# Sixteen one-column sums, in a row or one by one between 512-column products

**Trace summary.** How to read it: one execution, slowest core, us unless ns; L and a number is a source line. 1 busy time by engine, 2 the same in 40 slices (tenths; PEclk the granted TensorE clock), 3 DMA queues, 4 the chain that set the end, 5 groups by cost and what they waited for, 6 DMA issues and landing times.

```text
span 3432.2 us, 44159 instructions
## 1 busy us (share of the span) xinstructions
PE 3379.9 (98%) x15792; PEld 2785.6 (81%) x15792; DVE 2015.7 (59%) x3202; ACT 1436.9 (42%) x2515; POOL 1579.8 (46%) x829
## 2 busy tenths in 40 slices
PE   9999999999999999999999999999999999999998
PEld 8877887888888778878888887888888887888887
DVE  5775666112367656751223675769865676759953
ACT  3256743332333567442323456333333447333332
POOL 3447454444434574544443642445543641435543
PEclk9999999999999999999999999999999999999999
DMA  4311123222332111322343221532344221532322
GB/s 173 110 57 44 38 88 115 98 98 98 109 108 99 50 44 46 112 102 98 115 142 118 69 87 60 180 123 105 134 140 138 69 87 56 184 120 100 134 98 99
DMA packets 96890, 346.65 MB, mean 101 GB/s; under 512 B 12640, under 2 KB 13408, under 8 KB 96096
## 3 DMA queue, kind: packets, MB, share of 16 engines
q1 hardware_dynamic: 96736, 344.62, 28.9%
HBM read 338.15 MB, written 6.29 MB: 100 GB/s over the span
## 4 chain that ended last, share of the span: by engine, by line
PE 85%; DVE 8%; ACT 5%; issue 2%; ACTq 0%; DVEq 0%
PE ps L392 43%; PE ps L817 15%; PE ps L1426 4%; PE ps L550 4%; ACT arena L1299 3%; PE ps L403 3%; DVE split L1270 2%; PE ps L1709 2%; PE ps L1206 1%; PE ps L789 1%; PE ps L1919 1%; DVE ps L1262 1%; PE ps L805 1%; PE ps L1229 1%; PE ps L461 1%
## 5 line engine op out<-in xcount | busy, mean ns | idle before, releaser
L315 POOL TENSOR_TENSOR weights_lo<-arena,weights_hi 128x1024 fp32r<-128x1024 f32 x462 | 1169.4, 2532 | 1450.0 <-ACT weights_hi L285 1349.0
L285 ACT ACTIVATE weights_hi<-arena 128x1024 fp32r<-128x1024 f32 x490 | 516.8, 1055 | 609.0 <-PE ps L817 354.9
L392 PE MATMUL ps<-moving_hi,weights_hi 128*128 128x512 f32 x2144 | 536.3, 392 | 3.3 <-ACTq L278 1.8
L392 PE MATMUL ps<-moving_lo,weights_hi 128*128 128x512 f32 x2144 | 531.2, 390 | 0.0
L392 PE MATMUL ps<-moving_hi,weights_lo 128*128 128x512 f32 x2144 | 530.0, 389 | 0.0
L392 PEld LDWEIGHTS ps<-moving_hi,weights_hi 128*128 128x128 f32 x2144 | 399.8, 188 | 89.8 <-ACT weights_hi L285 4.0
L392 PEld LDWEIGHTS ps<-moving_hi,weights_lo 128*128 128x128 f32 x2144 | 402.2, 188 | 82.9
L392 PEld LDWEIGHTS ps<-moving_lo,weights_hi 128*128 128x128 f32 x2144 | 401.1, 188 | 83.8 <-issue 1.0
L336 DVE TENSOR_TENSOR moving_lo<-arena,moving_hi 128x512 fp32r<-128x512 f32 x196 | 204.5, 1094 | 224.0 <-ACT moving_hi L331 223.9
L534 POOL TENSOR_TENSOR weights_lo<-arena,weights_hi 128x512 fp32r<-128x512 f32 x80 | 104.9, 1321 | 274.2 <-ACT weights_hi L285 193.4
L1299 ACT ACTIVATE arena<-ps,arena 128x512 f32<-128x512 f32 (+1 forms) x320 | 165.9, 525 | 121.7 <-DVE arena L1262 121.5
(11 more groups left out here) (396 smaller groups left out, 5436.6 us busy)
## 6 DMA issues: line engine op xcount, KB each, us to landing
arena<-wstream SPq DMA_DIRECT2D x532, 512.0 KB, 3.3
arena<-modw SPq DMA_DIRECT2D x64, 512.0 KB, 3.9
arena<-modw_first SPq DMA_DIRECT2D x32, 512.0 KB, 4.1
layer_input<-arena SPq DMA_DIRECT2D x2, 2048.0 KB, 10.2
arena<-layer_input SPq DMA_DIRECT2D x2, 2048.0 KB, 8.1
arena<-xT SPq DMA_DIRECT2D x4, 512.0 KB, 5.6
outT<-arena SPq DMA_DIRECT2D x8, 256.0 KB, 2.1
arena<-con SPq DMA_DIRECT2D x1, 1285.0 KB, 10.5
```

The lines of the kernel that those rows point to most:

```text
L285: m.nc.scalar.activation(m.w_hi[:, (base + j) % 2, :], slab(m, base + at), ACT.Copy).then_inc(hi_ready, 1)
L315: m.nc.gpsimd.tensor_tensor(m.w_lo[:, n, :], slab(m, base + (j if at is None else at)), m.w_hi[:, n, :].bitcast(F32), ALU.subtract)\
L392: mm = m.nc.tensor.matmul(bank, unit_tile(w, k), a[:, k, :], start=(p == 0 and k == 0), stop=(p == 2 and k == KD - 1))
```

**Starting point.**

| what | before |
|---|---|
| median of three runs | 3432.82 us |
| the profiled execution: its own time, equal to its span | 3432.2 us |
| TensorE busy with products | 3379.9 us (98% of the span) |
| VectorE, ScalarE, GpSimd busy | 2015.7, 1436.9, 1579.8 us |
| VectorE, bias and gain in the first layer (L2869, L2873) | 2228.50 to 2228.93 us |
| share of the chain that ended last: TensorE, VectorE, ScalarE | 85%, 8%, 5% |
| first layer of the second stack: start of the sums, start of chunk 2 | 2224.05, 2234.71 us |
| second layer: start of the sums, start of chunk 2 | 2997.72, 3009.99 us |
| VectorE makes the eight `moving_lo` tiles, first layer | 2221.45 to 2228.57 us |
| the same, second layer | 2995.15 to 3002.28 us |

**Task.**

```python
def second_block(x, c, positions, mod_w, ..., w_out, w_up, conv_w, conv_b, w_down, final_g):
    for l in range(DEPTH):                              # DEPTH = 2, D_MODEL = 1024, SEQ = 512
        mod = c @ mod_w[l] + mod_b[l]                   # 6 * 1024 numbers for the whole sequence
        sh1, sc1, g1, sh2, sc2, g2 = [m[:, None, :] for m in jnp.split(mod, 6, axis=-1)]
        h = _rmsnorm(x, norm1_g[l]) * (1.0 + sc1) + sh1
        x = x + g1 * _mixer(h, positions, w_in[l], ..., w_out[l])
        h = _rmsnorm(x, norm2_g[l]) * (1.0 + sc2) + sh2
        x = x + g2 * _conv_ffn(h, w_up[l], conv_w[l], conv_b[l], w_down[l])
    return _rmsnorm(x, final_g)

def _mixer(h, positions, w_in, forget_bias, w_branch_a, w_branch_b, w_out):
    ...
    y_a = o_a.reshape(B, S, W_SPARSE) @ w_branch_a
    ...
    y_b = o_b.reshape(B, S, W_FOX) @ w_branch_b
    ...
    return (g_a * y_a + g_b * y_b) @ w_out              # "the merge", then "the output projection"
```

**Patch.** The sixteen sums of parts 2 and 4 are no longer issued together after chunk 1's high by high products. One is issued after each of chunk 1's eight high by low products, and one after each of its eight low by high products. The wait for VectorE's accumulators and for the free bank stands before the first of them. The semaphore on which VectorE's `dve_end` waits is raised by the last of them, which now stands behind the last product of chunk 1. Nothing changes in the programs of the other engines, and the number of instructions of TensorE stays the same.

```diff
--- before.py
+++ after.py
@@ -393,7 +393,7 @@
     return mm
 
 
-def first_products(pe, m, banks, hi_ready, lo_ready, src_hi, src_lo, chunk_done, after=After(), middle=None, lag=0, later=None):
+def first_products(pe, m, banks, hi_ready, lo_ready, src_hi, src_lo, chunk_done, after=After(), beside=None, lag=0, later=None):
 
 
     a_hi, a_lo = m.a_hi, m.a_lo
@@ -435,20 +435,24 @@
         take(pe, after.freed(1))
     for n, k in enumerate(order):
         product(1, m.w_hi, a_hi, k, start=(n == 0))
-    if middle:
-        middle(pe)
     for n, k in enumerate(order):
         pe.wait_ge(src_lo, n + 1)
         mm = product(0, m.w_hi, a_lo, k, stop=(n == KD - 1))
     mm.then_inc(chunk_done, 1)
-    for k in order:
+    for n, k in enumerate(order):
         product(1, m.w_hi, a_lo, k)
+        if beside:
+            beside(pe, n)
     if later:
         later(pe)
     pe.wait_ge(lo_ready, 2)
     for n, k in enumerate(order):
+        if beside and n:
+            beside(pe, KD - 1 + n)
         mm = product(1, m.w_lo, a_hi, k, stop=(n == KD - 1))
     mm.then_inc(chunk_done, 1)
+    if beside:
+        beside(pe, 2 * KD - 1)
 
 
 def last_products(pe, m, j, count, bank, hi_ready, lo_ready, released, chunk_done):
@@ -1528,10 +1532,13 @@
             dve.wait_ge(mod_biased, 2)
             modulated_gain(m, 1, 4, "g2")
 
-        def pe_tail(pe):
-            pe.wait_ge(gated, 8 * NB)
-            pe.wait_ge(mod_added, KD)
-            over_partitions(m, [m.mod_accs[:, q, :] for q in (0, 2)], 7).then_inc(mod_summed, 1)
+        def pe_tail(pe, n):
+            if n == 0:
+                pe.wait_ge(gated, 8 * NB)
+                pe.wait_ge(mod_added, KD)
+            mm = nc.tensor.matmul(m.ps[:, 7, n:n + 1], unit_tile(m.mod_accs[:, 2 * (n // KD), :], n % KD), m.ones[:, 0:1], start=True, stop=True)
+            if n == 2 * KD - 1:
+                mm.then_inc(mod_summed, 1)
 
         in_last = 4 * ((NB - 1) % 2)
 
```

**Predicted.** TensorE was taken to bound the kernel, waiting for VectorE's low tiles around the merge's end. Full-clock losses of 7.0 us plus an estimated 2 us per layer for half clock made 11 us: 3444 us, range 3437 to 3451.

**Outcome.** The edit cost 0.68% of the run time.

| | before | after |
|---|---|---|
| median of five runs | 3432.82 us (3428.74 to 3436.42) | 3456.34 us (3451.84 to 3460.21) |
| ratio | | 1.0068, 95% interval 1.0057 to 1.0080 |
| span of the profiled execution | 3432.2 us | 3454.6 us |
| mean granted clock over the span | 0.990 | 0.986 |
| first layer: chunk 1's first product to chunk 3's first | 18.08 us (2222.07 to 2240.15) | 30.63 us (2222.90 to 2253.53) |

The two stretches are 12.55 and 12.25 us longer, 24.8 us together, against 23.5 us between the medians: the whole loss lies where the change acts. By the page TensorE is busy for only 13.0 us more on a span that is 22.4 us longer, so some 9 us are new idle time. Of these 5.9 stand on the page before the products of L392 (9.2 instead of 3.3); the other 3 or so are waits for VectorE's low tiles, about 1.5 us in each layer.

A forecast was written before the change was run, and what follows sets the result against it.

The forecast's parts named there:

- TensorE waits for the low tiles once the sums no longer fill the time: At chunk 0's high by low products: TensorE comes at about 2224.0, waits for VectorE's tiles, ends the last at about 2228.8.
- The price of a sum between products: In chunk 1: the sixteen sums cost 3.49 us, as in a row; chunk 1 ends at 2235.9 against 2234.71.
- The new wait through VectorE and ScalarE: Before chunk 2: TensorE stands still for hand-over, bias and gain, addition, square and high weights, 3.1 us in each layer.
- The clock: Around the waits and the thin stretch: some products run at half clock again, an estimated 2 us per layer.
- the forecast 4.3 and 2.7: Loss in the first and second layer at full clock, +4.3 and +2.7 us, 7.0 us together.
- The way to end not slower: Sums hide under 512-column products and clock holds: 3.49 us less per layer, 3433 us; faster 0.04, same 0.15.

**Why the prediction was wrong.**

The prediction was 3444 us, 11 us slower, with 3451 as the upper bound; the kernel took 3456.34, 23.5 us slower. The direction and the mechanism of the new wait were right, and one term was far too small: the clock.

**The main cause.** The change turned one stretch of each layer's output projection into 16 pairs of a 512-column product and a one-column sum. They begin behind one wait of TensorE, for VectorE's low tiles (`moving_lo`), and end in another, for ScalarE's high weights of chunk 2. The clock fell to half in the first wait, the pairs did not bring it back, and they took 16 x 0.853 = 13.65 us instead of the 16 x 0.453 = 7.25 that they take at full clock. Behind them TensorE stood still for 3.1 us, because the sums' semaphore came late, and chunk 2 began at half clock. From chunk 1's first product to chunk 3's first, the two layers together took 24.8 us longer than before: about 17.3 of them are the half clock, 7.6 the work and the standing still at full clock. With TensorE's first wait filled with useless products and ScalarE's high weights made before the square that waits for the sums, the same pairs in the same place ran at full clock in both layers, and the kernel came down from 3456.34 to 3438.81 us (the kernel before took 3432.79 beside it); each of the two edits alone left it at 3448.87 and 3445.66.

**TensorE waits for the low tiles once the sums no longer fill the time: right.** Chunk 0's last high by low product was put at 6.7 us behind chunk 1's first product. The pairs began about 7.0 us behind it, VectorE's tiles being the limit; the last of chunk 0's products already ran at half clock.

**The price of a sum between products: right.** It was taken at the price in a row, 3.49 us for sixteen. At full clock a pair takes 0.453 us, of which the product is 0.227, so 0.226 for a sum, 3.6 us for sixteen. Put two by two between chunk 1's earlier products they cost 0.23 us each, and that kernel took 3438.40 us, against 3433.51 for the kernel before.

**The new wait through VectorE and ScalarE: right.** 3.1 us were forecast; from the end of the last pair to chunk 2's first product it was 3.10 us in the first layer and 3.09 in the second. Making the high weights ahead of the square took it away altogether, and that kernel took 3445.66 us.

**The clock: the step that failed.** The prediction added "an estimated 2 us per layer" for products at half clock, after the 1.7 us that half clock behind the row of sums had cost before in the first layer; in the second it had cost 3.3 (12.27 us from the sums' start to chunk 2's, against 10.66 in the first), which the prediction did not use. At full clock throughout, the stretch from chunk 1's first product to chunk 3's first would have taken about 22.6 us in the changed kernel (1.95 to the low products, 4.9 for those, as in a layer where the clock held, 7.25 for the pairs, 3.1 of standing still, 5.44 for chunk 2), 4.6 and 3.0 us more than before in the two layers, near the forecast 4.3 and 2.7. It took 30.63 and 31.92. So the clock cost 8.0 and 9.3 us instead of 2: 6.4 us of each in the pairs, 1.4 and 2.7 in chunk 2's products, 0.2 ahead of the pairs. The estimate took one low stretch like that of the kernel before, where the clock came back during the 16 products that followed the row. Here nothing but pairs followed, and the time at half clock lasted from about 2229 to 2249.5, some 20 us, where in the kernel before it was over by about 2232.4. Windows of the kernel before (length, busy time of PE, PEld, DVE, ACT and POOL, then the granted clock):

```profile
2228.00:2230.00 2.00, 2.00 (x9) 1.57 (x8) 0.90 (x4) 0.00 (x0) 0.00 (x0) 0.74 0.11 45
...
2232.00:2234.00 2.00, 2.00 (x9) 1.64 (x8) 0.92 (x1) 0.54 (x1) 1.38 (x1) 0.90 0.64 238
```

Their first line also shows that a wait is not the only thing ahead of a fall: there the clock fell behind the row of sums, with TensorE recorded as busy for 2.00 of 2.00 us.

With the sums in a row behind chunk 1, as late as in the change, the clock fell in the same wait, it was back at full within chunk 1's 16 products, and the kernel took 3446.90 us.

TensorE's records show it busy for 13.00 of the 13 us of pairs at 0.50 of the clock. The Trainium skill, in "TensorE: Matmul & The Clock Gate", Part 1, says that "the default state is throttled, and activity releases the throttle". The 512-column products behind the pairs, one directly behind the other, agree (0.63 of full speed from 2248 to 2250 us, 1.00 from 2250 to 2252); the pairs, recorded as just as busy, left the clock at half.

**The way to end not slower did not come.** In that case the sums were to hide under the products and the clock to hold; neither came. A pair costs a product and a sum at either clock.

What stays open: in the kernel with the high weights first, the same wait left the clock at half in one layer and at full in the other, and the runs do not show why; in the first the fall came just as the pairs began, in the changed kernel 0.9 and 1.6 us ahead of them. With both edits the median is 3.5 us further above before than the two stretches explain. In the profiled execution such a difference was there before the first stretch began, where the programs are alike; whether that holds for the median is not shown.

**What to carry to other kernels.**

Short products in a row that filled a wait for another engine cost little here (1.7 and 3.3 us of half clock in the two layers); moved out of the wait they are paid in full, and the wait itself becomes idle time that can lower TensorE's clock. When work is spread between wide products, read at which clock that stretch is entered, and whether dense products follow that would bring the clock back: here the stretch of one product and one sum in turn kept whichever level it began with. And follow the semaphore of what is moved to every engine that waits for it in order: ScalarE's next weights stood behind a square that stood behind the sums.

**What was not expected of the hardware.**

The pairs kept the clock level that they were entered at, for as long as they lasted: at half for 13.65 us in three layers of two kernels, at full for 7.25 us in five layers of three kernels, with the same instructions. Both kinds occurred in one execution of one kernel. With two sums behind each of eight products the level did not always last: in one layer of such a kernel the clock fell inside the stretch, at the sixth of these groups, with TensorE recorded as busy throughout. A sum of one column takes two records of 0.11 us at full clock, in a row as between products, and about 0.20 us at half clock (0.853 us of a pair less the 0.444 of a 512-column product, halved).
